# A two-layer trunk with experts: the product's split parts at another SBUF address, and a transpose between two down units

## The diff under test

Two things are done. In the allocation, hid_hi and hid_lo are taken out of ffn and stand right behind w_lo, at 96 to 112 KB of each partition, over four of the mixer's buffers (xbc, xs, xdt, cbm); hT_hi and hT_lo stay at 112 to 128 KB, x and xn go from 96 to 112 KB to 128 to 144 KB, and what follows moves with the sizes. In TensorE's order, in the loop's seven experts, the transposes of tile 6 go from ahead of the first down unit of tile 5 to between its two units, as the eighth expert already had them.

```diff
@@ -192,10 +192,18 @@
         w_lo = sb("w_lo", [P, NSP, UW], F32R)
+        mixer_low = ExitStack()
+        xbc = sb("xbc", [P, CC, S], F32, mixer_low)
+        xs = sb("xs", [P, TB, SSM_W], F32, mixer_low)
+        xdt = sb("xdt", [P, TB, SSM_W], F32, mixer_low)
+        cbm = sb("cbm", [P, SSM_G, TB, P], F32, mixer_low)
+        mixer_low.close()
+        hid_hi = sb("hid_hi", [P, 2, 4 * S], F32R)
+        hid_lo = sb("hid_lo", [P, 2, 4 * S], F32R)
+        hT_hi = sb("hT_hi", [P, KC, S], F32R)
+        hT_lo = sb("hT_lo", [P, KC, S], F32R)
         x = sb("x", [P, TB, D])
         xn = sb("xn", [P, TB, D])
-        hT_hi = sb("hT_hi", [P, KC, S], F32R)
-        hT_lo = sb("hT_lo", [P, KC, S], F32R)
@@ -220,15 +228,11 @@
         raw = sb("raw", [P, CC, S + CONV - 1], F32, mixer)
-        xbc = sb("xbc", [P, CC, S], F32, mixer)
...
-        xs = sb("xs", [P, TB, SSM_W], F32, mixer)
-        xdt = sb("xdt", [P, TB, SSM_W], F32, mixer)
         b_tok = sb("b_tok", [P, P], F32, mixer)
-        cbm = sb("cbm", [P, SSM_G, TB, P], F32, mixer)
@@ -252,8 +256,6 @@
         hid = sb("hid", [P, 4 * S], F32, ffn)
-        hid_hi = sb("hid_hi", [P, 2, 4 * S], F32R, ffn)
-        hid_lo = sb("hid_lo", [P, 2, 4 * S], F32R, ffn)
@@ -1935,7 +1937,7 @@
                     if (kind, t, half) == ("down", ET - 2, 0) and not last:
                         turn_rows(q + 1, n)
-                    if (kind, t, half) == ("down", ET - 2, 1 if last else 0):
+                    if (kind, t, half) == ("down", ET - 2, 1):
                         turn(q, ET - 1)
```

## The computation

```python
def swiglu(h, w_gate, w_up, w_down):
    return (jax.nn.silu(h @ w_gate) * (h @ w_up)) @ w_down

def moe_swiglu(h, router_w, e_gate, e_up, e_down):
    logits = (t @ router_w).astype(jnp.float32)
    top_val, top_idx = lax.top_k(logits, TOP_K)       # TOP_K 2 of N_EXPERTS 8
    gates = jax.nn.softmax(top_val, axis=-1)
    combine = jnp.sum(jax.nn.one_hot(top_idx, N_EXPERTS, dtype=jnp.float32) * gates[..., None], axis=1)
    for e in range(N_EXPERTS):
        y = swiglu(t, e_gate[e], e_up[e], e_down[e])  # 1024 -> 3584 -> 1024
        out = out + combine[:, e:e + 1].astype(t.dtype) * y
```

## Where the time went without the edit

| | |
|---|---|
| median of 3 | 1477.03 us |
| the profiled execution's own time | 1476.72 us |
| its span | 1474.8 us |
| PE, DVE, ACT busy | 97%, 79%, 67% |
| experts | from about 497 us of the span to its end |
| moved from HBM | 429.30 MB read, 297 GB/s over the span |
| PE, DVE and ACT busy in 624 to 751 us | 125.15, 111.02 and 93.90 us of 127 |
| DMA in 624 to 751 us | 368 GB/s |

### Profiler output for the unedited kernel

The page is one execution under the profiler, slowest core; times in us unless marked ns, Lnnn a source line. Parts: engine busy times, 40 slices in busy tenths (PEclk is TensorE's granted clock), DMA queues, the critical chain, the costliest instruction groups (busy, mean ns, idle before and its releaser), DMA issues.

```text
span 1474.8 us, 19889 instructions
## 1 busy us (share of the span) xinstructions
PE 1425.8 (97%) x7388; PEld 1196.9 (81%) x7388; DVE 1163.9 (79%) x1022; ACT 989.9 (67%) x949; POOL 48.6 (3%) x46
## 2 busy tenths in 40 slices
PE   8999999999997999999999999999999999999996
PEld 7887999989886788788788788778878878877884
DVE  5967555548866888888898888888889888888886
ACT  6665443436674777777777777777777777777774
POOL 2000000000000000000000000000000000000000
PEclk9999999999999999999999999999999999999998
DMA  9553555355327799999999999999999999999992
GB/s 356 189 172 117 174 196 173 125 168 185 130 86 257 260 372 377 332 387 388 321 388 388 354 355 388 381 327 387 388 321 388 388 354 354 388 384 325 386 388 96
DMA packets 216519, 438.46 MB, mean 297 GB/s; under 512 B 8384, under 2 KB 14672, under 8 KB 216464
## 3 DMA queue, kind: packets, MB, share of 16 engines
q1 hardware_dynamic: 212560, 423.51, 80.3%
q0 software_dynamic: 3904, 14.21, 3.2%
HBM read 429.30 MB, written 8.39 MB: 297 GB/s over the span
## 4 chain that ended last, share of the span: by engine, by line
PE 83%; DVE 8%; ACT 5%; issue 4%; DMA 0%; DVEq 0%; SPq 0%; ACTq 0%
PE ps L1481 80%; ACT w_hi L545 2%; DVE w_lo L923 2%; PE ps L1883 2%; DVE w_lo L901 1%; DVE hT_lo L926 1%; ACT w_hi L526 1%; ACT xn L554 0%; PE ps L1501 0%; DVE xn L926 0%; DVE hid L926 0%; DVE xbc L926 0%; DVE raw L923 0%; DMA x<-x_dram 0%; ACT hid_hi L545 0%
## 5 line engine op out<-in xcount | busy, mean ns | idle before, releaser
L923 DVE TENSOR_TENSOR w_lo<-stage,w_hi 128x2048 fp32r<-128x2048 f32 (+1 forms) x340 | 766.3, 2270 | 133.2 <-ACT w_hi L545 132.7
L545 ACT ACTIVATE w_hi<-stage 128x2048 fp32r<-128x2048 f32 x336 | 644.8, 1923 | 196.0 <-PE ps L1481 190.3
L1481 PE MATMUL ps<-w_hi,hT_hi 128*128 128x512 f32 (+1 forms) x1088 | 431.1, 396 | 5.7 <-DVE hT_lo L923 3.4
L1481 PE MATMUL ps<-w_hi,hT_lo 128*128 128x512 f32 (+1 forms) x1088 | 422.6, 388 | 0.0
L1481 PE MATMUL ps<-w_lo,hT_hi 128*128 128x512 f32 (+1 forms) x1088 | 422.0, 388 | 0.0
L1481 PEld LDWEIGHTS ps<-w_hi,hT_hi 128*128 128x128 f32 x1088 | 205.3, 189 | 51.9 <-issue 9.8
L1481 PEld LDWEIGHTS ps<-w_hi,hT_lo 128*128 128x128 f32 x1088 | 205.3, 189 | 43.3
L1481 PEld LDWEIGHTS ps<-w_lo,hT_hi 128*128 128x128 f32 x1088 | 205.6, 189 | 38.8
L901 DVE TENSOR_TENSOR w_lo<-stage,w_hi 128x2048 fp32r<-128x2048 f32 (+4 forms) x72 | 146.6, 2040 | 97.0 <-ACT w_hi L526 96.9
L1481 PE MATMUL ps<-w_hi,hid_hi 128*128 128x512 f32 (+1 forms) x536 | 213.6, 398 | 0.0
L1481 PE MATMUL ps<-w_hi,hid_lo 128*128 128x512 f32 (+1 forms) x536 | 212.4, 396 | 0.0
(11 more groups left out here) (237 smaller groups left out, 815.2 us busy)
## 6 DMA issues: line engine op xcount, KB each, us to landing
stage<-e_gate_dram SPq DMA_DIRECT2D x112, 1024.0 KB, 7.6
stage<-e_up_dram SPq DMA_DIRECT2D x112, 1024.0 KB, 7.7
stage<-e_down_dram SPq DMA_DIRECT2D x112, 1024.0 KB, 7.3
stage<-w_in_dram SPq DMA_DIRECT2D x20, 1024.0 KB, 7.1
stage<-w_gate_dram SPq DMA_DIRECT2D x10, 1024.0 KB, 5.1
stage<-w_up_dram SPq DMA_DIRECT2D x10, 1024.0 KB, 5.2
stage<-w_down_dram SPq DMA_DIRECT2D x10, 1024.0 KB, 4.9
stage<-w_out_dram SPq DMA_DIRECT2D x8, 1024.0 KB, 5.1
```

The source lines that it names most:

```text
L545: return nc.scalar.activation(out, in_, ACT.Copy)
L923: return nc.vector.tensor_tensor(out, a_, b_, op)
L1481: return nc.tensor.matmul(out, lhsT, rhs, start=start, stop=stop, skip_group_check=True)
```

## Timing with the edit

Run time went down by 1.4%.

The kernel takes 1459.88 us, median of 4 runs (1455.02 to 1460.14), against 1479.63 us for the kernel before (1476.82 to 1482.28, 4 runs): a ratio of 0.9864, 95% interval 0.9845 to 0.9884, so 17 to 23 us less.

A forecast was written before the change was run, and what follows sets the result against it. TensorE was taken to set the pace in the expert units. From 1477.0 us, 9.5 us for the wait and 9 us for the placement came off, giving 1458.5 us; the prediction was 1459 us, range 1452 to 1469.

The forecast's parts named there:

- The wait: Expert hand-overs: one down unit ahead of the transposes covers seven 1.56 us waits for hid, keeping 9.5 of 10.9 us.
- 0.2 us of each: Next expert's first gate product: part of each 1.56 us saved returns as longer waits for hT_lo, leaving 7 x 1.36 us.
- The pace: Down matmuls: hid's new address recovers 7.5 ns each, 10.1 us less about 1 us at hand-overs; somewhat likelier than not.
- The strongest way to no gain: Hand-overs: later transposes hold back splits, TensorE waits for w_lo, the 10.9 us return with 0.2 us more each; 1478.5 us.
- the weight transfers cap the faster stage: Expert units: TensorE running 1% to 2% faster asks more of the weight transfers, which may cap the gain a little.

## Looking back

### Why the prediction was right

**The main cause.** The gain has two parts that add up. With the transposes moved alone, the kernel takes 1466.55 us and the expert stage falls by 12.6 us; with the new placement of the buffers alone, it takes 1466.63 us and the stage falls by 8.6 us; with both it falls by 20.9 us, from 954.6 to 933.7, and the kernel goes from 1479.63 to 1459.88 us. The larger part is a wait of TensorE for VectorE's hid at seven hand-overs between experts, 12.6 us of its weight loads before and none after; the other is the pace of the down product's matmuls, 234.1 ns apart before and 227.0 after. That pace follows the distance of the stationary operand (hid's split parts) from the weight parts, modulo 256 bytes: 96 before and 0 after.

**The wait.** It was said that one down unit of 2.8 us, put ahead of the transposes, would cover the 1.56 us for which they waited for hid, seven times. It did: no such wait is left, and the transposes start 1.1 us after hid ends. The term was sized too small, 9.5 us for 12.6, by two steps. First, 0.2 us of each was expected to come back as waits for hT_lo; with the transposes moved alone those waits stayed at 1.7 us in all (1.8 before), so the chain that makes hT_lo moved forward by as much as TensorE did. Second, the sum began from the 10.9 us for which the matmuls had waited, while the weight loads of the same transposes had waited 12.6 us, seven times 1.8. A hand-over, from the first matmul that turns the next expert's rows to its first gate matmul, took 14.33 us before and 12.53 with the transposes moved alone: 1.80 us less each time, as the loads' row says.

**The pace.** It was said, and held for somewhat likelier than not, that the address of the stationary operand costs the 7.5 ns between down and gate-up matmuls, that this is worth 10.1 us, and that 1 us of it is lost at the hand-overs. 1344 matmuls x 7.1 ns are 9.5 us; with the placement alone the waits for hT_lo grew by 1.1 us and the stage fell by 8.6. The size was right. What the prediction pointed to in the address, that hid lay well above the weight parts and hT near them, was wrong. With the transposes moved and hid high, where it was, but shifted by 160 bytes, the down matmuls were 227.0 ns apart and the kernel took 1460.57 us, the change's time. With the change's placement, but hid 32 bytes further and hT 64 bytes further, all units were 233.3 to 233.4 ns apart; the kernel took 1476.56 us, and the stage 955.2 us, 13 us more than with the transposes moved alone. Shifting everything by 64 bytes, weights and all, cost nothing (227.0 ns, 1457.26 us). What decides is the distance between stationary operand and weight parts modulo 256 bytes: 0 is fast, and 32, 64, 96 and 128 are slow. Since the stage buffers kept their distance from the weight parts in every run, it stays open whether the weight parts count as TensorE's moving operand or for what the other engines and the transfers do in that block. That the change hit the right distance was luck: it put hid_hi behind buffers whose sizes are multiples of 8 KB, where before it stood behind tables of odd sizes. A low place alone would not have done it, as the run with hid 32 bytes further shows.

The Trainium skill's page "TensorE: Matmul & The Clock Gate", in "Step-by-step: what each phase is for", says that TensorE has two independent read ports into SBUF, so that loading the next weights takes nothing from the running matmul. The traces agree as far as a load, 188 ns in both profiles, lies within the 227 or 234 ns between two matmuls. But the same loads and matmuls go 5.6 to 7.1 ns further apart at the wrong distance. Whether that is the two reads meeting, or one of them meeting another engine's, no run here shows.

**The risk.** The strongest way to no gain, that later transposes hold back the splits so that TensorE waits for w_lo, didn't come about: its waits for w_lo were 2.1 us before and 2.0 after. Nor did the weight transfers cap the faster stage: in the kernel after, ScalarE's copies of the expert units into w_hi stood idle for TensorE in 163.3 of their 169.1 idle us. TensorE's waits for w_lo over the experts, before and after, and the row of those copies after:

```profile
PE ps L1481 <- DVE w_lo L923: 2.1, 7, 0.3
...
PE ps L1483 <- DVE w_lo L925: 2.0, 7, 0.3
...
L547 ACT ACTIVATE w_hi<-stage 128x2048 fp32r<-128x2048 f32 x336 | 644.6, 1922 | 169.1 <-PE ps L1483 163.3
```

**The total.** 1459 us was predicted and 1459.88 measured, and that they meet so closely is partly luck. The wait was worth 3 us more than said. But the prediction started from 1477.03 us for the kernel before, whose executions fall near 1477 and near 1482 us; the median of four is 1479.63. The gain was predicted at 18 us and measured at 19.75, or 20.9 in the stage.

### What to carry to other kernels

Where matmuls of the same shape run at two paces within a kernel, compare the start addresses of their two operands: 160 bytes of padding, which brought stationary operand and weight parts to the same remainder modulo 256 bytes, made the matmuls of a TensorE-bound product follow each other 3% faster here, and an odd-sized table allocated ahead of a buffer can take that away. This was seen for float32 matmuls of a 128x128 stationary operand and 512 moving columns only. Where TensorE waits for an operand that another engine makes, put an independent unit at least as long as the wait in front, and size the gain by the wait of the weight loads.

### What the runs showed that was not expected

- The pace depends on the distance modulo 256 bytes, with 3% between right and wrong; and a slow pace lingers: behind a slow down unit in the kernel before, gate matmuls that are otherwise 0.227 us apart start 0.23 us apart for about seven matmuls (682.53, 682.77, 683.00, 683.23 us). They do so behind the four transposes of hid in every run too; where all units are slow, it can't be told apart. Why is open.
- Executions of one kernel fall about 5 us apart (1455 or 1460 us after, 1477 or 1482 us before), and the two profiled ones, one of each kernel, show where such a difference arises: the first projection's matmuls keep a slower pace until 16.6 us of the span in one and until 22.0 us in the other, and at 30 us the second stands 4.3 us behind. Kernel before, then kernel after, around 19 us:

```profile
19.09 0.28 PE L1481 MATMUL ps<-hT_hi,w_lo 128*128 128x256 f32 x1
19.21 0.28 PE L1481 MATMUL ps<-hT_hi,w_hi 128*128 128x256 f32 x1
```

```profile
19.21 0.41 PE L1483 MATMUL ps<-hT_lo,w_hi 128*128 128x256 f32 x1
19.43 0.41 PE L1483 MATMUL ps<-hT_hi,w_lo 128*128 128x256 f32 x1
```

One distance is 0.12 us, the other 0.21. In the kernel before, the granted clock was 0.50 (1.2 GHz) from 14 to 16 us, where the distance was 0.21 us, and 1.00 (2.4 GHz) from 17 to 20 us, where it was 0.12. For the kernel after the profile shows 1.00 from 17 to 21 us too, though the distance was 0.21 us there, so in it the lower level is concluded from the pace alone. The Trainium skill's page "TensorE: Matmul & The Clock Gate" says in "What's actually happening" that the number of slow matmuls at the start of one and the same kernel differs from run to run. The two traces show such a difference, but between two kernels whose first projection is alike, not between two runs of one.
